# Two gate rows per layer: spread over the partitions by DMA instead of by matrix products, and an earlier wait for the query projection

## The diff under test

The diagonals and the eight row products are gone. ScalarE's DMA queue writes a gate column to DRAM (`save_gate`, 4 KB), and later reads it back into all partitions (`load_gate`, 128 copies of the 4 KB row). The readers of the rows wait for the arrival (`g1_in`, `g2_in`). Gate g2 of layer 0 and g1 of layer 1 are saved after the heads, g2 of layer 1 after the last section; the two loads of layer 1 are issued near the end of layer 0's experts. The projection of the next head's queries waits for `section_summed` (the sums in `cols`) and no more for `late_added` (the bias added to them). The first spare buffer's load waits for the last head's output, no more for the second row product.

```diff
     o += [("value", (k,), "VS"[k % 2]) for k in range(KT)]
     for s in range(2, EARLY):
         o += conditioning(s)
-    return o + [("row", (2, 0), "S"), ("row", (2, 1), "S")]
+    return o
 def product_and_route(kind):
...
             o += [("shift", (), "V")]
         if t:
             o += [("logit", (t - 1,), "V")]
-    if kind == "mix":
-        o += [("row", (5, 0), "S"), ("row", (5, 1), "S")]
     o += [("hT", (T - 1, 0), "V"), ("hT", (T - 1, 1), "S"), ("logit", (T - 1,), "V")]
     o += [("affT", (), "S")]
     if kind == "mix":
...
     spec = [("spec", (i, h), "S") for i in range(2) for h in range(2)]
     o = turn(0) + spec
     g, a = glu(0, 0)
-    o += [g] + turn(1) + [a] + turn(2) + [("row", (2, 0), "S"), ("row", (2, 1), "S")]
+    o += [g] + turn(1) + [a] + turn(2)
     g, a = glu(0, 1)
-    o += [g, a] + turn(3) + [("row", (5, 0), "S"), ("row", (5, 1), "S")]
+    o += [g, a] + turn(3)
     for t in (1, 2):
         g, a = glu(t, 0)
         o += [g] + pair("fwd", t - 1) + [a] + pair("inv", t - 1)
...
         bias_row = y_win[:, 1, :]
-        diags = {(0, 2): exps_flat[:, 0:D], (0, 5): exps_flat[:, 0:D], (1, 2): y_win[:, 0, :],
-                 (1, 5): products[:, 0, :]}
-        assert exps_flat[:, 0:D].offset + D <= arena[:, ROUTE:].offset
-        diags = {key: v.rearrange("p (k n) -> p k n", k=K8) for key, v in diags.items()}
...
         xs_rows = [xn[:, i, :] for i in range(2)]
+        gates_dram = [[nc.dram_tensor(f"gates{l}{s}", (D,), fp32, kind="Internal").ap() for s in (2, 5)]
+                      for l in range(2)]
         xn_dram = [nc.dram_tensor(f"xn_rows{i}", (N, D), fp32, kind="Internal").ap() for i in range(2)]
...
                         if q == SPARE[0] and l == 0:
-                            sp.wait_ge(filled, place(0, "row", 5, 1) + 1)
+                            sp.wait_ge(o_done, HEADS)
                         elif q == SPARE[0]:
...
                     last = nc.tensor.matmul(B, kvT[:, kt * 128:(kt + 1) * 128], w, start=True, stop=True)
-                elif kind == "row":
-                    s, half = args
-                    pe.wait_ge(diag_ready, 2 * l + (1 if s == 2 else 2))
-                    diag = diags[(int(l), s)]
-                    last = nc.tensor.matmul(B, ones[:, :], diag[:, 4 * half:4 * half + 4, :].rearrange("p a b -> p (a b)"),
-                                            start=True, stop=True)
                 elif kind == "mix":
...
                 if not isinstance(h, int) or 0 < h <= LATE:
-                    pe.wait_ge(late_added, h)
+                    pe.wait_ge(section_summed, h)
                 elif h > LATE:
...
                 act_e.dma_start(xn_dram[l][t * 128:(t + 1) * 128, :], xn[:, t, :]).then_inc(xn_saved, 16)
+
+            def save_gate(l, s):
+                act_e.dma_start(column(gates_dram[l][s // 3]), cols[:, l, s, 0, :]).then_inc(gates_saved, 16)
+
+            def load_gate(l, s, saved):
+                act_e.wait_ge(gates_saved, 16 * saved)
+                row, arrived = ((g1_row, g1_in), (g2_row, g2_in))[s // 3]
+                act_e.dma_start(row[:, :], gates_dram[l][s // 3].unsqueeze(0).to_broadcast([128, D])).then_inc(arrived, 16)
...
                     sc.activation(sig, sig, ACT.Sigmoid).then_inc(sig_done, 1)
+                    return
+                if kind == "sel" and args in ((2, 1), (SECTIONS - 1, 1)):
+                    act_e.wait_ge(drained_v, drains("V", n))
+                    save_gate(*((0, 2) if args[0] == 2 else (1, 5)))
                     return
...
             sc.activation(kT_odd[64:128, :], kT[64:128, :], ACT.Copy).then_inc(odd_keys_set, 1)
+            load_gate(0, 2, 1)
             queries(0)
...
             output(HEADS // 2 - 1, 1)
+            act_e.wait_ge(late_added, LATE)
+            save_gate(0, 5)
+            save_gate(1, 2)
             for n in range(len(L0), IN_L1):
+                if n == place(0, "mix", 1, 1):
+                    load_gate(0, 5, 3)
                 drain(n)
...
             mixture(0)
+            load_gate(1, 2, 4)
+            act_e.wait_ge(y_done, 2 * PAIRS)
+            load_gate(1, 5, 4)
             for t in range(T):
...
-            def make_diag(l, s):
-                v.tensor_tensor(diags[(l, s)], ident.unsqueeze(1).to_broadcast([128, K8, 128]),
-                                cols[:, l, s, 0, :].unsqueeze(2).to_broadcast([128, K8, 128]), ALU.mult)\
-                 .then_inc(diag_ready, 1)
-
             def residual(l, t, half, B):
...
                 if t == 0 and half == 0:
-                    dve.wait_ge(drained_s, drains("S", place(l, "row", 2, 1)))
+                    dve.wait_ge(g1_in, 16 * (l + 1))
                 v.tensor_tensor(tmp, B, g1_row[:, half * N:(half + 1) * N], ALU.mult).then_inc(drained_v, 1)
...
                         dve.wait_ge(drained_s, drains("S", place(1, "spec", 1, 1)))
-                        dve.wait_ge(drained_s, drains("S", place(1, "row", 5, 1)))
                     for i in range(2):
...
             dve.wait_ge(late_added, LATE)
-            make_diag(0, 5)
             chain(amplitude(0, 1))
...
                 dve.wait_ge(iota_set, l + 1)
+                dve.wait_ge(g2_in, 16 * (l + 1))
                 pair(l, 0, True, True)
...
-            pool.wait_ge(filled, place(1, "pwg", 0, 0) + 1)
-
-            def make_diag(s):
-
-                p.tensor_tensor(diags[(1, s)], ident.unsqueeze(1).to_broadcast([128, K8, 128]),
-                                cols[:, 1, s, 0, :].unsqueeze(2).to_broadcast([128, K8, 128]), ALU.mult)\
-                 .then_inc(diag_ready, 1)
-
-            make_diag(2)
-            make_diag(5)
             pool.wait_ge(bias_in, 16)
-            pool.wait_ge(drained_s, drains("S", place(1, "row", 2, 1)))
+            pool.wait_ge(g1_in, 32)
             chain(p.tensor_tensor(bias_row, bias_row, g1_row[:, :], ALU.mult))
```

More of the change, by code:

```diff
@@ L425, in build @@
         ssq_ready, rstd_ready, xn_ready, x_updated = map(sem, ("ssq_ready", "rstd_ready", "xn_ready", "x_updated"))
-        cols_ready, diag_ready = sem("cols_ready"), sem("diag_ready")
+        cols_ready, gates_saved, g1_in, g2_in = map(sem, ("cols_ready", "gates_saved", "g1_in", "g2_in"))
         late_filled, late_rows, late_turned, late_summed, late_added, section_summed = map(
@@ L1150, in drain @@
                     last = sc.activation(values[:, args[0], :], B, ACT.Copy)
[L1151 to L1154, removed]
                 elif kind in ("hT", "h1T"):
@@ L1428, in drain @@
                             last.then_inc(modulated_v, 1)
-                    if s == 2:
-                        make_diag(0, 2)
                     return
@@ L1471, in drain @@
                     last = v.tensor_copy(values[:, args[0], :], B)
[L1472 to L1475, removed]
                 elif kind in ("mix", "pw2"):
```

## The computation

```
def reference(x, c, ctx, c_ctx, ada_w, ada_b, ...):
    for l in range(DEPTH):
        m = jax.nn.silu(c) @ ada_w[l] + ada_b[l]
        sh1, sc1, g1, sh2, sc2, g2 = [t[:, None, :] for t in jnp.split(m, 6, axis=-1)]
        h = modulate(rms_norm(x, norm1_g[l]), sh1, sc1)
        if even:
            ...
            y = jnp.concatenate([pool, attn], axis=-1) @ mix_w_out[i]
        else:
            y = conformer_conv(h, *conv_args)
        x = x + g1 * y
        h2 = modulate(rms_norm(x, norm2_g[l]), sh2, sc2)
        x = x + g2 * expert_choice_moe(h2, router_w[l], exp_wg[l], exp_wu[l], exp_wd[l])
    return rms_norm(x, final_g)
```

## The kernel as it stood

| | |
|---|---|
| median of 3 runs | 1600.47 us (1597.49 to 1601.32) |
| profiled execution, its own time | 1601.56 us |
| span of its trace | 1600.0 us |
| TensorE matmul busy | 1444.2 us (90%) |
| VectorE busy | 435.4 us (27%) |
| ScalarE busy | 238.5 us (15%) |
| mean DMA rate over the span | 312 GB/s |
| chain that ended last: PE / DMA / DVE | 59% / 32% / 5% |

### Its profile

The page is one execution under the profiler, slowest core; times in us unless marked ns, Lnnn a source line. Parts: engine busy times, 40 slices in busy tenths (PEclk is TensorE's granted clock), DMA queues, the critical chain, the costliest instruction groups (busy, mean ns, idle before and its releaser), DMA issues.

```text
span 1600.0 us, 15356 instructions
## 1 busy us (share of the span) xinstructions
PE 1444.2 (90%) x5913; PEld 594.8 (37%) x5913; DVE 435.4 (27%) x853; ACT 238.5 (15%) x477; POOL 74.3 (5%) x153
## 2 busy tenths in 40 slices
PE   4998998997999998898989999996999998898996
PEld 2553555553433332232323444453433322323322
DVE  2114666434121211121113232535112111111113
ACT  3224333111100010010002211220100101000001
POOL 1000000000000000000001300000000000000001
PEclk9999999998999999999998999997999999999999
DMA  9739652039999999999999102207899999999995
GB/s 347 284 109 366 213 205 106 7 116 406 420 422 420 421 421 422 422 422 421 421 422 380 46 0 105 105 27 289 350 386 422 420 422 422 421 422 422 422 422 208
DMA packets 94193, 499.27 MB, mean 312 GB/s; under 512 B 6920, under 2 KB 7967, under 8 KB 44862
## 3 DMA queue, kind: packets, MB, share of 16 engines
q1 hardware_dynamic: 88064, 485.22, 74.7%
q0 software_dynamic: 2304, 8.39, 1.4%
q10 hardware_dynamic: 3774, 4.93, 0.8%
HBM read 492.23 MB, written 6.29 MB: 312 GB/s over the span
## 4 chain that ended last, share of the span: by engine, by line
PE 59%; DMA 32%; DVE 5%; issue 1%; ACT 1%; ACTq 1%; POOL 0%; DVEq 0%; POOLq 0%; SPq 0%
PE PS L996 22%; DMA ring<-in_exp_wu_dram 16%; DMA ring<-in_exp_wd_dram 15%; PE PS L790 7%; PE PS L702 4%; PE PS L651 3%; PE PS L822 3%; PE PS L621 3%; PE PS L1010 3%; PE PS L864 2%; PE PS L633 2%; PE PS L658 1%; PE PS L885 1%; PE PS L805 1%; PE PS L798 1%
## 5 line engine op out<-in xcount | busy, mean ns | idle before, releaser
L996 PE MATMUL PS<-ring,arena 128*64 128x512 f32 x2976 | 672.6, 599 | 55.7 <-DMA ring<-in_exp_wg_dram 18.4
L996 PEld LDWEIGHTS PS<-ring,arena 128*64 128x64 f32 x2976 | 215.8, 137 | 493.7 <-issue 370.5
L1654 DVE TENSOR_TENSOR x<-x,PS 128x512 f32<-128x512 f32 x128 | 87.9, 687 | 472.2 <-PE PS L1010 472.2
L1010 PE MATMUL PS<-arena 128*128 128x512 f32 x256 | 141.5, 641 | 3.7 <-DVE arena L1681 3.2
L790 PE MATMUL PS<-ring,hT 128*128 128x512 f32 x256 | 115.1, 605 | 0.0
L1290 ACT ACTIVATE arena<-PS 128x512 f32<-128x512 f32 x32 | 17.4, 594 | 466.7 <-PE PS L996 466.7
L1681 DVE SCALAR_TENSOR_TENSOR arena<-PS,arena,g_row 128x512 f32<-128x512 f32 x32 | 22.6, 747 | 225.4 <-PE PS L996 225.4
L1010 PEld LDWEIGHTS PS<-arena 128*128 128x128 f32 x256 | 38.3, 188 | 105.1 <-issue 96.9
L621 PE MATMUL PS<-ident,arena 128*128 128x128 f32 (+5 forms) x393 | 54.2, 278 | 24.9 <-DVE arena L1672 17.8
L790 PEld LDWEIGHTS PS<-ring,hT 128*128 128x128 f32 x256 | 49.3, 194 | 62.2 <-issue 62.2
L633 PE MATMUL PS<-ring,cond 128*32 128x512 f32 x384 | 51.0, 663 | 15.2 <-DMA ring<-in_ada_w_dram 14.3
(11 more groups left out here) (177 smaller groups left out, 1041.6 us busy)
## 6 DMA issues: line engine op xcount, KB each, us to landing
ring<-in_exp_wg_dram SPq DMA_DIRECT2D x64, 2048.0 KB, 22.5
ring<-in_exp_wd_dram SPq DMA_DIRECT2D x62, 2048.0 KB, 26.1
ring<-in_exp_wu_dram SPq DMA_DIRECT2D x60, 2048.0 KB, 25.9
ring<-in_ada_w_dram SPq DMA_DIRECT2D x24, 2048.0 KB, 11.4
ring<-in_conv_w_pw_dram SPq DMA_DIRECT2D x6, 2048.0 KB, 19.9
ring<-in_mix_w_out_dram SPq DMA_DIRECT2D x2, 2048.0 KB, 9.8
xn_rows<-xn ACTq DMA_DIRECT2D x8, 512.0 KB, 3.9
arena<-in_exp_wu_dram SPq DMA_DIRECT2D x2, 2048.0 KB
```

The costliest lines, as they stand in the source:

```text
L996: last = nc.tensor.matmul(PS[64 * e:64 * e + 64, bank + half, :], lhs[:, k, 64 * e:64 * e + 64], w[e][kk][:, half * N:(half + 1) * N], sta ...
L1010: nc.tensor.matmul(PS[:, 6 + i % 2, :], hot[:, (i // 2) * 128:(i // 2 + 1) * 128], y_rows[:, (i % 2) * N:(i % 2 + 1) * N], start=True, sto ...
L1654: v.tensor_tensor(part, part, PS[:, 6 + i % 2, :], ALU.add).then_inc(scat_added, 1)
```

## Forecast, written ahead of the run

It took TensorE and its waits to set the pace where the change acts, expert weights' transfers only from about 548 and again 1280 us; gains of 2.7, 5, 2.3 and 3.4 (13.4) less 1.4 gave 1588 us, range 1583 to 1595.

## On the chip

New time over old: 0.9967, so close to no change.

The changed kernel took 1595.89 us (median of 20 runs, 1590.47 to 1598.93), beside it the kernel before 1601.12 us (20 runs): a ratio of 0.9967, 95% interval 0.9958 to 0.9976, or 5.3 us less. The change is faster, but by well under half of what was forecast, and the time lies 0.9 us above the forecast range. The profiled execution took 1598.6 us, 2.7 us over the median of its kernel.

The account below looks back on a forecast made before the run.

Parts of the forecast that it names:

- The cost of the gates' loads: Four 0.5 MB loads, two near 850 us delaying convolution weights 1 to 2.5 us, and ScalarE's issues; 1.4 us off.
- End of the opening: Before the first query projection: without two row products and evictions it waits only for the last bias addition; 2.7 us gained.
- Heads: Attention, six heads: waiting for the sums skips about 0.8 of 1.2 us in each; 5 us gained.
- Behind the mixing product: Without row evictions between the square and the transposed tile's eviction, logits start near 352.5 instead of 354.92; 2.3 us gained.
- Convolution: Four row products on the chain of waits go, two groups of 1.72 us; 3.4 us gained.

Follow-up runs that it names:

- ScalarE kept busy: Changed kernel plus two unused 128x1024 ScalarE copies between the last square and the last transposed tile's eviction; 1595.35 us, ratio 0.9975 to the kernel before.
- the extra product: Changed kernel plus one unused TensorE product between the last transposes and last logits of layer 0; 1593.77 us, ratio 0.9966 to the kernel before.

## Review

### Why the prediction was wrong

**The main cause.** The forecast was 1588 us, 13.4 us of gains less 1.4; the kernel took 1595.89, where the kernel before took 1601.12 beside it. Most of what is missing went into a new wait for a transfer in the second attention head: TensorE stood idle for 6.2 us in the profiled execution (4.1 to 4.7 us in three other kernels with the same transfers there) for a 2 MB block of conditioning weights, and then ran at half clock (3.64 us for what had taken 1.92). Two things made the wait. TensorE wanted the block at 153.2 us and not at 156.0, 3.8 us earlier against the work ahead, which was itself 1.0 us late in this trace. And the change put a load of its own, of 0.5 MB, among the blocks: with that load moved away, 2.5 us of the wait stayed. The 2.8 us won ahead of the heads and the gain of that head went into it, and more. With nothing changed but the order of the loads, so that this block is issued ahead of 4 MB that are wanted over 200 us later, the kernel took 1588.13 us, a ratio of 0.9927 (0.9900 to 0.9955) to the kernel before, where the changed kernel has 0.9967. The same reordering in the kernel before gave 1.0006: before the change the block landed in time.

**The step that failed.** "Where the change acts, the kernel runs at the pace of TensorE and of what TensorE waits for; only from about 548 us ... do the expert weights' transfers set the pace." That left out the opening and the first heads, where the transfers were queued to the limit as well. The trace before has no wait for the block, and I took this for slack. There was next to none: the transfers run without a pause from about 128 to 158 us, and with the changed kernel's transfers the block lands 17 to 19 us after its issue, when TensorE wants it after 13. With the gate's load moved away, the block's first product came 30.2 us after the issue of the mixing product's weights (126.17 to 156.33); the same distance in the kernel before (from 124.57) gives 154.7 us, 1.2 us ahead of the block's use there at 155.97. By this estimate, TensorE's 3.8 us become a wait of 2.6 us, and 2.5 were measured. An absent wait says that a transfer came in time, not how long before. The DMA share of 5 us windows, about 1.0 from 130 to 155 us in the kernel before, was there to be read.

**The cost of the gates' loads: named, in the wrong place.** The 1.4 us were meant for two loads near 850 us and for ScalarE's issues. No wait for convolution weights showed there. The load that cost was the first, issued at 136 us among the blocks: with it moved to an idle stretch the block came 1.8 to 3.7 us sooner after the first query projection (20.6 us for 22.4 to 24.2), and the wait was 2.5 us. The Trainium skill says in *DMA: Bandwidth & Descriptors*, section "Issuing engines are not separate DMA queues", that transfers started by different engines run on the same 16 DMA engines and interleave; the traces agree, as this load came from ScalarE's queue and delayed one from SyncE's.

**End of the opening, 2.7 us for the row products that no longer stand ahead of the first query projection: right, not kept.** The first projection came 2.8 us earlier against the work ahead of it (136.94 to 135.18, while that work was 1.0 us late). The wait in the second head took it.

**Heads, 5 us for a shorter wait of the query projection: right in size.** With the block in time, six heads took 4.8 us less (109.6 for 114.4 from the first projection to the seventh). In the changed kernel four of them gave 3.3 us. Putting the old wait back alone gave a ratio of 0.9998 (0.9982 to 1.0014), so without the shorter wait hardly anything of the change was left.

**Behind the mixing product, 2.3 us for the row evictions ahead of the last logits: a step that failed as well.** Counted from the end of the last mixing product, the logits started 2.1 us earlier (4.0 us for 6.0) but ended only 0.9 us earlier, since they took 3.05 us for 1.93 at a granted clock of 0.59. And an earlier end is worth nothing there: in the two kernels where the logits ran at full clock and ended 2.1 us earlier than before (5.9 us for 8.0), the last scatter came 502.3 and 503.6 us after the mixing product, for 502.4 before. The experts' transfers start when the last mixing product has freed their buffers, ahead of all this, and in seven traces whose logits end 5.9 to 8.0 us after it the stage takes 502.3 to 503.6 us. That I read the transfers as pacing the stage only from 548 us is the same fault as above.

**Convolution, 3.4 us for four row products: right.** They were on the chain, and 3.45 us are gone between 878 and 923 us. Ahead of that stretch the forecast had no term, yet the work from the convolution's first products to its second group got shorter too, because less of it ran at a low clock: 16.6 us in both traces with row products, 14.9 in the changed kernel, 13.2 to 13.3 in the five others without them. No run isolates the reason.

**The sum.** Opening 2.8, heads 4.8 and convolution 3.4 make 11.0 us, and the kernel with the reordered loads is 11.0 us faster than the one before (1588.13 for 1599.15). So close a match is partly luck: the interval of that ratio spans 7 to 16 us, and in that kernel's trace 3.3 us more were gained by the clock at the start of the convolution and 1.2 us lost in the experts' stage, neither of them in this sum. In the changed kernel the heads' wait leaves 5.3 us. The profiled pair shows only 3.0 us, as the changed kernel's profiled execution took 2.7 us more than the median and had the longest wait.

### What to carry to other kernels

Before a forecast lets TensorE start earlier, ask of each transfer ahead when it lands and not only whether it is waited for; where the DMA share is near 1.0, a block without a wait may have no slack at all, and TensorE's gain turns into a wait. Then look at the order of issue: blocks wanted 200 us later stood ahead of one wanted within 15 us, and reordering was worth 6.4 us once the change had made it matter, and nothing before. A small load that replaces matrix products is cheap only where the transfers are idle. And a granted clock seen in one trace is not yet an effect of the change: look at the same rows in the traces of other kernels before giving it a cause.

### What the runs showed of the hardware

A load of 0.5 MB from ScalarE's queue, put among 2 MB loads at about 390 GB/s, delayed one of them by 1.8 to 3.7 us, where its bytes take 1.3 us. Why it is more was not tried.

The granted clock of the same short stretch differs from trace to trace. The 16 matmul instructions of the last logits, behind 1.27 us of idle time in all four cases, took 3.05 us (clock 0.59) in the changed kernel, 2.84 (0.64) with the old wait for the bias, 2.50 (0.73) with the first gate load moved and 1.93 (1.00) with the loads reordered. Behind 1.67 us of idle time, with row products run shortly ahead, they took 1.93 us (1.00), and behind 2.76 us 3.56 us (0.50). So a wait of this length doesn't decide the clock by itself. In the convolution, the first eight matmul instructions are the same in every kernel here, and they took 5.76 us in both traces of kernels with row products, at a clock of 0.62,

```profile
861.40:867.20 5.80, 5.80 (x10) 1.99 (x9) 2.03 (x5) 3.29 (x7) 0.74 (x2) 0.62 1.04 381
```

and 3.6 us in four of the six without them, here the one with ScalarE kept busy, whose clock there was 1.00 (the column before the last two, in both windows):

```profile
864.50:868.10 3.60, 3.60 (x9) 1.38 (x9) 2.03 (x5) 3.29 (x7) 0.74 (x2) 1.00 1.04 347
```

In the changed kernel it was 4.20 us at 0.85, and in the one with the extra product 3.88 at 0.92. That is most of the 1.7 us by which the changed kernel's trace is shorter between the last scatter of layer 0's experts and the second group of products of the convolution; no run isolates its cause. The Trainium skill's *TensorE: Matmul & The Clock Gate*, section "What's actually happening", says that the number of matmuls that one kernel runs at the lower rate from its start differs between runs. The logits' four lengths behind the same wait are in keeping with that, but the traces here, one for each kernel, can't tell such a difference from one that a kernel makes.
